# A decoder layer on eight cores: five expert dots moved to GpSimd and ScalarE, expert rows traded between partitions 64 apart

**Profiler page.** How to read it: one execution, slowest core, us unless ns; L and a number is a source line. 1 busy time by engine, 2 the same in 40 slices (tenths; PEclk the granted TensorE clock), 3 DMA queues, 4 the chain that set the end, 5 groups by cost and what they waited for, 6 DMA issues and landing times.

```text
span 466.8 us, 4794 instructions; the slowest of 8 cores (463.0 to 466.8 us)
## 1 busy us (share of the span) xinstructions
PE 286.6 (61%) x1726; PEld 118.5 (25%) x1726; DVE 151.2 (32%) x313; ACT 57.4 (12%) x98; POOL 67.4 (14%) x75
## 2 busy tenths in 40 slices
PE   0499879756956565666647664373500497659665
PEld 0296245212722122101013221162200132022001
DVE  0323111000401000000020073478999999930001
ACT  2421210000001000200000001023305132001000
POOL 2100000000000000000000013224322334467100
PEclk9999889999965556555557555576555667759766
DMA  7999999999999999999999999999999999999981
GB/s 214 331 338 338 343 331 346 342 324 345 333 343 345 343 341 332 331 345 346 339 338 340 336 331 343 340 336 340 339 342 332 333 345 334 327 287 343 341 306 36
DMA packets 22639, 151.93 MB, mean 325 GB/s; under 512 B 3792, under 2 KB 4048, under 8 KB 4180
## 3 DMA queue, kind: packets, MB, share of 16 engines
q1 hardware_dynamic: 13104, 94.51, 59.9%
q0 software_dynamic: 9216, 56.67, 35.8%
q10 hardware_dynamic: 296, 0.45, 0.3%
HBM read 161.80 MB, written 0.26 MB: 347 GB/s over the span
## 4 chain that ended last, share of the span: by engine, by line
DMA 33%; SPq 29%; issue 14%; DVE 14%; PE 8%; ACT 1%; DVEq 1%; POOL 0%; POOLq 0%; ACTq 0%
SPq L252 28%; DMA ring<-weights 24%; DMA ring<-expert_v,v_idx 6%; DVE xnT L876 4%; DMA ring<-expert_u,idx 4%; DVE x_nat L884 3%; PE ps L532 3%; PE ps L393 2%; PE ps L502 1%; PE ps L315 1%; PE ps L480 1%; DVE x_nat L811 0%; PE ps L372 0%; PE ps L441 0%; DVE x_nat L823 0%
## 5 line engine op out<-in xcount | busy, mean ns | idle before, releaser
L315 PE MATMUL ps<-ring,xnT 128*32 128x256 f32 (+1 forms) x512 | 67.1, 553 | 30.9 <-DMA ring<-weights 30.9
L876 DVE SCALAR_TENSOR_TENSOR xnT<-ring,ps 128x2048 f32<-128x2048 f32 x32 | 71.4, 2284 | 9.0 <-DMA ring<-expert_u,idx 9.0
L287 POOL DMA_INDIRECT ring<-expert_u,idx x32 | 30.3, 946 | 216.8 <-DVE idx L840 154.1
L532 PE MATMUL ps<-ring,x_nat 128*32 128x512 f32 x256 | 40.7, 762 | 13.3 <-DMA ring<-expert_v,v_idx 13.3
L315 PEld LDWEIGHTS ps<-ring,xnT 128*32 128x32 f32 (+1 forms) x512 | 23.8, 139 | 73.9 <-issue 71.2
L441 PE MATMUL ps<-ring,mixT 128*32 128x512 f32 x128 | 31.0, 1057 | 17.7 <-DMA ring<-weights 16.9
L315 PE MATMUL ps<-ring,work 128*32 128x256 f32 x256 | 25.5, 550 | 20.5 <-DMA ring<-weights 20.5
L296 POOL DMA_INDIRECT ring<-expert_v,v_idx x32 | 31.8, 993 | 30.3 <-DVE xnT L876 22.4
L510 PE MATMUL ps<-work,rows 128*128 128x512 f32 x8 | 6.1, 932 | 22.3 <-DVE x_nat L920 22.3
L315 PEld LDWEIGHTS ps<-ring,work 128*32 128x32 f32 x256 | 9.9, 143 | 36.0 <-issue 34.3
L532 PEld LDWEIGHTS ps<-ring,x_nat 128*32 128x32 f32 x256 | 7.7, 121 | 44.6 <-issue 44.5
(11 more groups left out here) (221 smaller groups left out, 279.8 us busy)
## 6 DMA issues: line engine op xcount, KB each, us to landing
ring<-weights SPq DMA_DIRECT2D x88, 1024.0 KB, 33.7
x_nat<-x_window SPq DMA_DIRECT2D x2, 1024.0 KB, 10.2
ring<-expert_u,idx POOLq DMA_INDIRECT x32, 16.3
ring<-expert_v,v_idx POOLq DMA_INDIRECT x32, 14.0
smalls<-small ACTq DMA_DIRECT2D x1, 297.5 KB, 8.9
out<-work SPq DMA_DIRECT2D x1, 128.0 KB, 1.7
out<-work ACTq DMA_DIRECT2D x1, 128.0 KB, 1.8
sxT<-gains ACTq DMA_DIRECT2D x1, 18.0 KB
```

The costliest lines, as they stand in the source:

```text
L287: pool.indirect_dma_start(ring[:, slot(n), :], None, expert_u, bass.IndirectOffsetOnAxis(ap=idx[:, g, k:k + 1], axis=0))\
L315: last = nc.tensor.matmul(ps[g * rows_of:(g + 1) * rows_of, bank, 0:width], lhs(k, g), w[:, kk * 1024 + g * width:kk * 1024 + (g + 1) * wi ...
L532: last = nc.tensor.matmul(ps[b * OWN:(b + 1) * OWN, 4, :], spread[:, g, k, :], v[:, b * BLOCK:(b + 1) * BLOCK], start=False, stop=g == 1 a ...
L876: nc.vector.scalar_tensor_tensor(out=products[k % 2], in0=u, scalar=1.0, in1=x_rep, op0=ALU.mult, op1=ALU.mult, accum_out=dots[:, g, k:k + ...
```

**Old kernel.**

| | before |
|---|---|
| median of 3 runs | 467.08 us (467.05 to 467.97) |
| the profiled execution | 468.35 us |
| its span (slowest core, core 4) | 466.8 us (all cores 463.0 to 466.8) |
| PE / VectorE / ScalarE / GpSimd busy | 286.6 / 151.2 / 57.4 / 67.4 us |

**Reference program.**

```python
def peer_ffn(xn, w_query, sub_keys_1, sub_keys_2, expert_u, expert_v):
    ...
    v1, i1 = lax.top_k(s1, PEER_TOPK)
    v2, i2 = lax.top_k(s2, PEER_TOPK)
    cand = (v1[..., :, None] + v2[..., None, :]).reshape(t, PEER_HEADS, PEER_TOPK * PEER_TOPK)
    sc, ci = lax.top_k(cand, PEER_TOPK)
    a = ci // PEER_TOPK
    bsel = ci % PEER_TOPK
    idx = jnp.take_along_axis(i1, a, axis=-1) * N_KEYS + jnp.take_along_axis(i2, bsel, axis=-1)
    gate = jax.nn.softmax(sc.astype(jnp.float32), axis=-1).astype(xn.dtype)
    ...
        u = jnp.take(expert_u, ib, axis=0)
        act = jax.nn.gelu(jnp.einsum('td,thkd->thk', xb, u), approximate=False)
        vv = jnp.take(expert_v, ib, axis=0)
        return jnp.einsum('thk,thkd->td', gb * act, vv)
```

**Change tried.** Five of the 32 dots (numbers 5, 6, 11 and 12 of the first choice, 1 of the second) are split: GpSimd multiplies the tile by x, which ScalarE has copied out of PSUM into SBUF, and ScalarE adds the product up. The dots that stay on VectorE write their unneeded product over the tile itself. Partitions p and p+64 tell each other by TensorE, through a matrix that swaps the halves, which experts they have and which rows they do not read. Where exactly one of the two would read a row of a v tile, they take turns: where the turn says so, the other one reads it, and its column of `spread` is moved over to that partition by a second matmul. The count of rows read does not change. The second choice finds its 16 experts in one go and no longer in two halves. Near the end, one reciprocal is computed ahead of the wait for the other sum.

```diff
+BY_POOL = (5, 6, 11, 12, TOPK + 1)
...
+PARTNER_BANKS = (7, 5)
...
-        ident = sb("ident", [P, P])[:, :]
+        ident_twice = sb("ident_twice", [P, P + P // 2])
+        ident, partner = ident_twice[:, 0:P], ident_twice[:, P // 2:]
...
+        match_rows = match.rearrange("p s k a -> p (s k) a")
+        to_partner = match_rows[:, 0:2, :]
+        one_of_two, flip, turn, here, come, go, stay, own_index = (match_rows[:, 2 + i, :] for i in range(8))
+        going = G[:, 2 * BLOCK:3 * BLOCK].rearrange("p (k t) -> p k t", t=OWN)
...
-        products = [xnT[:, i * UC:(i + 1) * UC, :].rearrange("p k t -> p (k t)") for i in range(2)]
+        x_spread_sb = xnT[:, 0:UC, :].rearrange("p k t -> p (k t)")
...
+        def dve_dots(m):
+
+            return m - sum(1 for k in BY_POOL if k < m)
...
             m = before - WEIGHT_TILES
-            if m < 2 * TOPK:
-                eng.wait_ge(dotted, m + 1)
+            if m in BY_POOL:
+                eng.wait_ge(summed_by_act, BY_POOL.index(m) + 1)
+            elif m < 2 * TOPK:
+                eng.wait_ge(dotted, dve_dots(m + 1))
             else:
                 eng.wait_ge(summed, m - 2 * TOPK + 1)
...
+                def multiply(i):
+
+                    pool.wait_ge(x_spread, 1)
+                    wait_landed(pool, u_tile(0, BY_POOL[i]))
+                    u = ring[:, slot(u_tile(0, BY_POOL[i])), :]
+                    nc.gpsimd.tensor_tensor(u, u, x_spread_sb, ALU.mult).then_inc(multiplied, 1)
+
                 for g in range(2):
                     for k in range(TOPK):
                         if k % HALF == 0:
                             pool.wait_ge(idx_ready, 2 * g + k // HALF + 1)
                         n = u_tile(g, k)
+                        if g == 1 and k == 5:
+                            multiply(0)
+                            multiply(1)
+                        if g == 1 and k == 9:
+                            multiply(2)
+                            multiply(3)
                         free_slot(pool, n)
                         if g == 0 and k >= IN_FLIGHT:
                             wait_landed(pool, u_tile(0, k - IN_FLIGHT))
...
                             ring[:, slot(n), :], None, expert_u,
                             bass.IndirectOffsetOnAxis(ap=idx[:, g, k:k + 1], axis=0))\
                             .then_inc(gathered[slot(n)], 16)
+                multiply(4)
                 for g in range(2):
                     pool.wait_ge(v_idx_ready, g + 1)
                     for k in range(TOPK):
...
+                def partners(g, values):
+                    return nc.tensor.matmul(ps[:, PARTNER_BANKS[g], 0:values.shape[-1]], partner, values, start=True, stop=True)
+
+                def swap_unused(g):
+                    pe.wait_ge(unused_known, g + 1)
+                    partners(g, unused).then_inc(partner_known, 1)
+
+                def even_out(g):
+                    pe.wait_ge(parted, g + 1)
+                    nc.tensor.matmul(ps[:, SPREAD_BANKS[g], :], ident, spread[:, g, :, :].rearrange("p k t -> p (k t)"),
+                                     start=True, stop=False, skip_group_check=True)
+                    nc.tensor.matmul(ps[:, SPREAD_BANKS[g], :], partner, going.rearrange("p k t -> p (k t)"),
+                                     start=False, stop=True, skip_group_check=True).then_inc(evened, 1)
+
                 pe.wait_ge(names_copied, 8)
+                pe.wait_ge(constants, 4)
+                partners(0, idx_f[:, :, :].rearrange("p g k -> p (g k)")).then_inc(partner_known, 1)
                 count_sharers(0, True, True)
                 pe.wait_ge(beyond_ready, 1)
                 count_sharers(1, True, False)
+                swap_unused(0)
                 main_part(0, True, False)
                 shared_part(0, False, True).then_inc(mixed, 1)
                 shared_part(1, True, False)
                 count_sharers(2, False, True)
+                even_out(0)
 
                 for g in range(2):
                     pe.wait_ge(spread_ready, g + 1)
                     for k in range(TOPK):
                         if g == 0 and k == HALF:
+                            swap_unused(1)
+                        if g == 0 and k == HALF + 2:
                             shared_part(2, False, False)
                             main_part(1, False, True).then_inc(mixed, 1)
+                        if g == 0 and k == HALF + 5:
+                            even_out(1)
                         v = weight_tile(v_tile(g, k))
                         for b in range(4):
                             last = nc.tensor.matmul(ps[b * OWN:(b + 1) * OWN, 4, :], spread[:, g, k, :],
...
+                def sum_product(i):
+
+                    act.wait_ge(multiplied, i + 1)
+                    u = ring[:, slot(u_tile(0, BY_POOL[i])), :]
+                    nc.scalar.activation(u, u, ACT.Copy, accum_out=all_dots[:, BY_POOL[i]:BY_POOL[i] + 1])\
+                        .then_inc(summed_by_act, 1)
+
                 for g in range(2):
                     act.wait_ge(tile_used, last_of(f"query{g}"))
                     nc.scalar.activation(q_sb[:, :], ps[:, 4 + g, 0:T], ACT.Copy).then_inc(q_copied, 1)
...
                         copy_names(0)
                     act.wait_ge(soft_in, g + 1)
                     nc.scalar.activation(gate[:, g, :], gate[:, g, :], ACT.Exp).then_inc(soft_out, 1)
+                    if g == 0:
+                        act.wait_ge(rep_done, 1)
+                        nc.scalar.activation(x_spread_sb, x_rep, ACT.Copy).then_inc(x_spread, 1)
                 copy_names(1)
                 routes(0)
+                sum_product(0)
+                sum_product(1)
+                sum_product(2)
                 routes(1)
+                sum_product(3)
                 for g in range(2):
-                    act.wait_ge(dotted, TOPK * (g + 1))
+                    act.wait_ge(dotted, dve_dots(TOPK * (g + 1)))
+                    act.wait_ge(summed_by_act, 4 + g)
                     nc.scalar.activation(acts[:, g, :], dots[:, g, :], ACT.Gelu).then_inc(acts_ready, 1)
-                    act.wait_ge(mixed, g + 1)
+                    if g == 0:
+                        sum_product(4)
+                        act.wait_ge(mixed, 1)
+                        routes(2)
+                    act.wait_ge(evened, g + 1)
                     nc.scalar.activation(spread[:, g, :, :].rearrange("p k t -> p (k t)"), ps[:, SPREAD_BANKS[g], :], ACT.Copy)\
                         .then_inc(spread_ready, 1)
-                    if g == 0:
-                        routes(2)
                 nc.scalar.activation(WARM, WARM, ACT.Sqrt)
                 act.wait_ge(summed, 2 * TOPK)
                 nc.scalar.activation(xn2, ps[:, 4, :], ACT.Square, accum_out=SQ).then_inc(squared, 1)
...
 
                 def inverse_root_of_mean(summed_up, rooted):
 
+                    dve.wait_ge(rooted, 1)
+                    nc.vector.reciprocal(INV, ROOT)
                     dve.wait_ge(summed_up, 2)
                     chain(nc.vector.tensor_scalar(MS, ps[:, 7, 0:1], 1.0 / D, EPS, ALU.mult, ALU.add))
-                    dve.wait_ge(rooted, 1)
-                    chain(nc.vector.reciprocal(INV, ROOT))
                     chain(nc.vector.scalar_tensor_tensor(out=TMP, in0=INV, scalar=MS, in1=INV, op0=ALU.mult, op1=ALU.mult))
                     chain(nc.vector.tensor_scalar(TMP, TMP, -0.5, 1.5, ALU.mult, ALU.add))
...
+                    if g == 0:
+                        experts_of(g, slice(0, HALF), 1)
                     chain(next8(by_pair))
-                    experts_of(g, 1)
+                    if g == 0:
+                        experts_of(g, slice(HALF, TOPK), 1)
+                    else:
+                        experts_of(g, slice(0, TOPK), 2)
 
                     nc.vector.tensor_scalar(gate[:, g, :], best_v[:, :], best_v[:, 0:1], None, ALU.subtract)\
                         .then_inc(soft_in, 1)
...
                 def dot(g, k):
+                    if TOPK * g + k in BY_POOL:
+                        return
                     n = u_tile(g, k)
-                    done = TOPK * g + k
-                    if done >= 2:
-                        dve.wait_ge(dotted, done - 1)
                     wait_landed(dve, n)
                     u = ring[:, slot(n), :]
-                    nc.vector.scalar_tensor_tensor(out=products[k % 2], in0=u, scalar=1.0, in1=x_rep, op0=ALU.mult, op1=ALU.mult,
+                    nc.vector.scalar_tensor_tensor(out=u, in0=u, scalar=1.0, in1=x_rep, op0=ALU.mult, op1=ALU.mult,
                                                    accum_out=dots[:, g, k:k + 1]).then_inc(dotted, 1)
 
                 def find_shares(i):
...
                     nc.vector.tensor_scalar(beyond[:, g, :], sharers, 0.0, float(NK * NK), ALU.is_equal, ALU.mult)\
                         .then_inc(beyond_ready, 1)
 
+                def choose_sides():
+
```

(83 more changed lines are left out.)

**After the run.** The edit cost 1.9% of the run time.

The changed kernel takes 476.32 us (median of 4, 476.12 to 476.64) beside 467.52 us for the kernel before (median of 4). The ratio is 1.0186 (95% interval 1.0172 to 1.0199), so the change makes it slower by 8.7 us, where 3.7 us less was forecast. The number of bytes read is the same on the same core (core 6: 152.39 MB before, 152.40 MB after).

A forecast was written before the change was run, and what follows sets the result against it. The prediction took the expert part to be bound by the transfers. Evener lists 2.5 us, the dip and its neighbours about 1 us and the early reciprocal 0.2 us summed to 3.7 us won: 463.4 us, between 458.8 and 468.5.

The forecast's parts named there:

- VectorE's relief: Expert part: five dots of 2.28 us taken off VectorE free 11.4 us there, choice halves about 2; none counted as time won.
- the small steps that the diff adds: On VectorE: partner choice, sides and parting add some 8 us, set against the freed time; none of the difference counted.
- The multiplies cost at least the 1.89 us of GpSimd's one-input copy: On GpSimd: each multiply takes at least the 1.89 us of its one-input copy, and the multiplies hold back gathers.
- The strongest way to the other side: Multiplies hold back gathers, ScalarE's sums the routes, partner steps the second indices; if queues run dry, 471 us; slower: chance 0.22.
- Turns between partners even the lists: Last tiles: even lists would end some 5 us earlier; turns even pairs only, so half was counted, 2.5 us.
- The dip at 410 us: DMA share falls to 0.70 at 410 us, worth 0.6 us, neighbours as much again; about 1 us of it won.
- the early reciprocal: Near the end, one reciprocal computed ahead of a wait was said to give 0.2 us.

**Why the prediction was wrong.**

The main cause of the 8.7 us is that GpSimd's five multiplies stop VectorE. While a multiply of two SBUF tensors (4.51 us each) runs, a VectorE instruction of 16 elements that takes 0.18 us otherwise takes until the multiply's end: 8.36, 6.09 and 4.31 us in the changed kernel, 18.2 us lost for 11 us of dots saved. Slots and v indices (which rows of the second table to gather) then come late, and the DMA engines, full before, run dry twice. With each multiply replaced by seven iotas (instructions that only write a count, 0.56 us each) that hold GpSimd at least as long, the kernel took 466.2 us, a ratio of 0.9999 to the kernel before.

- *VectorE's relief counts for nothing, since the transfers fill the stretch.* Right for the balance that the prediction drew, dots given back less steps added: with both in place and the multiplies replaced by iotas, the time did not move (0.9999). The relief by itself is not worth nothing, though: it offset the 3.2 to 3.5 us that the added steps cost with all dots on VectorE. And the step after it was wrong: from "a lighter VectorE gains nothing" it was taken that VectorE's side of the sum could be left out. The transfers wait for nobody only as long as the slots come in time. Before, 9.7 and 9.8 us passed from one gather to the next and the DMA share stayed at 0.99; the 15.6 us in the changed kernel brought it down to 0.11. (The page before has the engines at nine tenths until 443 us and at eight tenths in the slice up to 455 us, not at nine until 455.)
- *VectorE's costs are the small steps that the diff adds, some 8 us.* This is the step that failed: the sum had no term for VectorE being held while GpSimd multiplies, and what the runs showed in its place is 18.2 us. They lie in instructions that the diff does not touch, and the sum went by durations of the trace before, where GpSimd ran only gathers beside them. The Trainium skill, page "SBUF — State Buffer", section "Who interferes with whom", states it: a VectorE instruction with two SBUF inputs contends with a GpSimd instruction that reads SBUF, one in a 2-port mode contends with GpSimd, and whichever issues second is blocked for the whole of the other's instruction. The trace agrees: the two-input 128x16 instruction took 4.31 us and the one-input conversion 8.36 and 6.09 us, while a search over 2,048 elements inside a multiply kept its 2.29 us. Whether the conversion ran in a 2-port mode no run shows.
- *The multiplies cost at least the 1.89 us of GpSimd's one-input copy.* The bound held but was far off as a size: 4.51 us. The Trainium skill, page "GPSIMD Engine Reference", section "Elementwise — side-by-side cycle accounting", gives 4,497 ns for a two-input add of 2,048 fp32 elements, and the trace agrees with it.
- *The strongest way to the other side, 471 us: multiplies hold back gathers, ScalarE's sums hold back the routes, partner steps delay the second v indices by 4 us.* The direction was right and part of the mechanism too. But with GpSimd held as long by iotas, and ScalarE's five sums still in the kernel, none of the loss was left (466.2 us), so these two are not its cause. The partner steps have a part: with all dots back on VectorE the indices came 3.3 us later behind the last dot (4.5 against 1.3 us on core 0), the DMA engines idled 3.1 to 3.4 us more, and the kernel was slower by a ratio of 1.0069 and 1.0076. The chance given to this side, 0.22, was too small: it named steps that stand between the last dot and the gathers, on a stretch where the DMA share was already down to 0.70.
- *Turns between partners even the lists, 2.5 us.* Not shown. With the same steps and the turns switched off the ratio was 1.0089 against 1.0076 with them, 0.6 us, inside the noise. It may be anything up to 2.4 us. And the 5.28 us of sums over the last three tiles, from which the forecast took its gain, was partly the clock's: in the kernel before, the eight matmuls of one tile take 1.07 us at a granted clock of 1.00 (2.4 GHz) and 1.94 us at 0.50 (1.2 GHz), and core 4 ended at 0.50. At the end of the changed kernel core 6 ran at 1.00 and kept up tile by tile. In both, TensorE worked tile by tile with waits of 0.2 to 1.8 us for the transfers between, so why the clock stood differently stays open.
- *The dip at 410 us, 1 us, and the early reciprocal, 0.2 us.* With the iotas in place of the multiplies the idle DMA time of 400 to 424 us fell from 0.75 to 0.24 us (mean of the cores), and rose by 0.4 us in 350 to 380 us. Nothing was left of it.

The parts add up. The dots moved without anything else of the change cost 5.3 us (472.75 us), the rest of the change without them 3.2 to 3.5 us, together 8.5 to 8.8 of the 8.7 us. Each time the DMA engines' added idle time is about the time lost, but for the changed kernel, where it is 6.6 us and the other 2.1 us stay open.

**What to carry to other kernels.**

Before work moves to GpSimd, look at what VectorE does in the same microseconds: a two-input GpSimd instruction can hold a 0.18 us VectorE step for its whole length, and the profile books that as busy time of VectorE. In a stretch where the DMA engines are full, sooner indices earned nothing here (2.6 us sooner than before, ratio 0.9999), but later ones were paid for (3.0 us later, 3.2 to 3.5 us of time); so price what a change adds between the last result and the next gather first. Count the DMA engines' idle time per stretch over all cores: here it gave the measured difference of each kernel within 1 us, but for the changed kernel itself (6.6 of 8.7 us).

**What the runs showed of the hardware.**

Which VectorE instructions are held was not expected: the conversion of 16 elements from uint32 to fp32 in SBUF and the two-input SBUF instruction were, on all eight cores of both kernels with multiplies; the index search was not. Beside iotas of 0.56 us, which only write, two-input steps of 16 elements kept 0.17 to 0.18 us and the dots 2.28 us, while the one-input conversion took 0.18 to 0.51 us and other one-input steps up to 0.59 us: those still waited, but for no more than about one iota. No dot ran wholly inside a multiply, so whether the dots, with one input in PSUM, are held by one stays open.
